# Handing the lines of a token to its expert and back: by products on TensorE instead of through DRAM

## The diff under test

The lines no longer go through DRAM. Each item's input is made on TensorE as a product of a one-hot choice matrix (which token sits in which slot, with the token's norm factor) and the tokens, while the item before runs, and VectorE turns it. An item's output is given back by a product with the turned choice matrix, which carries the gate weights, and VectorE adds the result to a running total, while the next item runs. The output is stored from that total in four pieces. The table of places is made by GpSimd and spread over the partitions by TensorE. The two small experts stand at items 1 and 4, and a third one, the last item, is computed for 64 slots as well.

```diff
-SMALL_AT = (1, 6)
+SMALL_AT = (1, 4)
+SMALLS = len(SMALL_AT) + 1
...
+MOST = E + (2 * T + SMALLS * SHIFT) // TILE
...
+BLOCKS = T // 32
...
-        job(("gather", n), 6 + n)
+        job(("xg", n), (5, 2)[n])
...
+        inner(("next", b), (5, 2)[b])
+    for n in range(4):
+        inner(("back", n), (0, 1, 3, 4)[n])
...
-        item_rows = nc.dram_tensor("item_rows", (E + 2 * T // TILE, TILE, D), F32, kind="Internal")
...
-        x_rows, item_x = area(4096, TT, D), area(8000, GROUPS, PIECE)
+        total = hT[:, :, :].rearrange("p c t -> p (c t)").rearrange("p (a d) -> p a d", a=TT)
...
-        yt = area(10258, GROUPS, PIECE)
...
+        yt = area(8000, GROUPS, PIECE)
...
+        turning = xn[:, :, :].rearrange("p c t -> p (c t)")[:, 0:BLOCKS * TILE].rearrange("p (k s) -> p k s", k=BLOCKS)
+        sel_back = xn[:, :, :].rearrange("p c t -> p (c t)")[:, BLOCKS * TILE:2 * BLOCKS * TILE].rearrange("p (a k t) -> p a k t", a=GROUPS, k=BLOCKS)
+        by_item = area(7540, TT, 2, ITEMS)
...
+        by_slot = area(9536, BLOCKS, 2, ITEMS)
...
-            evacuated(sp, ("down", 3))
-            for n in range(E + 2 * T // TILE):
-                sp.dma_start(item_rows.ap()[n], hT[0:TILE, 0:KC // 2, :].rearrange("p c t -> p (c t)")).then_inc(rows_set, 16)
...
-            for tt in range(TT):
-                sp.wait_ge(combined, tt + 1)
-                sp.dma_start(out[0, P * tt:P * tt + P, :], acc[:, tt, :]).then_inc(stored, 16)
-            sp.wait_ge(stored, 16 * TT)
+            for h in range(2):
+                sp.wait_ge(combined, 2 * h + 2)
+                for tt in range(TT):
+                    v = slice(512 * h, 512 * h + 512)
+                    sp.dma_start(out[0, P * tt:P * tt + P, v], total[:, tt, v]).then_inc(stored, 16)
+            sp.wait_ge(stored, 16 * 2 * TT)
...
-            pool.wait_ge(tok_rstd_ready, 1)
-            for tt in range(TT):
-                pool.tensor_scalar(x_rows[:, tt, :], acc[:, tt, :], tok_rstd[:, tt:tt + 1], None, ALU.mult).then_inc(x_rows_ready, 1)
...
-            turn_rows = (first_row, second_row, third_row)
...
-            everything = item_rows.ap().rearrange("i p d -> (i p) d")
-            pool.wait_ge(x_rows_ready, TT)
...
             for tt in range(TT):
-                for a in range(2):
-                    pool.indirect_dma_start(everything, bass.IndirectOffsetOnAxis(row_at[:, tt, a:a + 1], 0), x_rows[:, tt, :],
-                                            None).then_inc(x_scattered, 16)
+                picked(by_item[:, tt, 0, :], cand_pos[:, tt, :, :].rearrange("p n e -> p (n e)"))
             pool.wait_ge(top_sig, 2)
...
-            pool.wait_ge(x_scattered, 16 * 2 * TT)
-
-            def load_rows(i, src):
-                pool.wait_ge(x_ready, i + 1)
-                for n in range(4):
-                    pool.dma_start(item_x[32 * n:32 * n + 32, :, :],
-                                   src[:, :, PIECE * n:PIECE * n + PIECE].rearrange("o (a t) d -> t (o a) d", t=32)).then_inc(item_x_in, 16)
-
-            def keep_rows(i):
-                for n in range(2):
-                    b, k = bank_count(("y", n), i)
-                    pool.wait_ge(bank_free[b], k + 1)
-                rows_i = item_rows.ap()[bass.ds(i, 1)]
-                for n in range(4):
-                    pool.dma_start(rows_i[:, :, PIECE * n:PIECE * n + PIECE].rearrange("o (a t) d -> t (o a) d", t=32),
-                                   yt[32 * n:32 * n + 32, :, :]).then_inc(rows_kept, 16)
-                pool.wait_ge(rows_kept, i * 64 + 64)
-                pool.tensor_tensor(spare, spare, spare, ALU.add).then_inc(rows_free, 1)
-
-            def rows_again(a):
-                for tt in range(TT):
-                    pool.indirect_dma_start(picked_rows[tt][a], None, everything,
-                                            bass.IndirectOffsetOnAxis(row_at[:, tt, a:a + 1], 0)).then_inc(rows_back[2 * tt + a], 16)
-
-            with pool.Fori(0, n_before_last) as i:
-                load_rows(i, item_rows.ap()[bass.ds(i + 1, 1)])
-                keep_rows(i)
-            pool.wait_ge(row_index, 2)
-            load_rows(n_before_last, item_rows.ap()[bass.ds(n_before_last - 1, 1)])
-            rows_again(0)
-            keep_rows(n_before_last)
-            rows_again(1)
...
+            link(pool.tensor_tensor(weight_hit, oh, tw[:, :, 1:3].unsqueeze(3).to_broadcast([P, TT, 2, E]), ALU.mult))
+            link(pool.tensor_tensor(expert_w, weight_hit[:, :, 0, :], weight_hit[:, :, 1, :], ALU.add))
+            link(pool.tensor_copy(cand_w, expert_w.unsqueeze(2).to_broadcast(by_turn)))
+            for tt in range(TT):
+                picked(by_item[:, tt, 1, :], cand_w[:, tt, :, :].rearrange("p n e -> p (n e)"), placed if tt == TT - 1 else None)
...
-            act.wait_ge(small_loaded, 16 * 8)
-            for n in range(2):
-                filled(act, ("gather", n))
-                for m in range(4):
-                    c = 4 * n + m
-                    last = act.activation(XT[:, :, c, :], ps[:, 6 + n, TILE * m:TILE * m + TILE].rearrange("p (a t) -> p a t", a=GROUPS),
-                                          ACT.Copy, scale=x_gain[:, c:c + 1])
-                last.then_inc(bank_free[6 + n], 1)
-            act.activation(x_mark, eps[:, :], ACT.Copy).then_inc(x_ready, 1)
...
+            def item_acts(i, small):
+
                 for j in range(TILES):
                     if j:
                         act.wait_ge(hidden_turned, i * TILES + j)
-                    else:
-                        act.wait_ge(x_scattered, 16 * 2 * TT)
...
-                    if n == 0:
-                        kept(act, i)
-                    groups = slice(0, 2) if n == 0 else slice(2, GROUPS)
-                    act.activation(yt[:, groups, :], ps[:, b, 0:PIECE * (2 - n)].rearrange("p (a d) -> p a d", d=PIECE), ACT.Copy).then_inc(bank_free[b], 1)
+                    v = ps[:, b, 0:PIECE * (2 - n)].rearrange("p (a d) -> p a d", d=PIECE)
+                    if n == 0 and small:
+                        act.activation(yt[:, 1:2, :], v[:, 1:2, :], ACT.Copy).then_inc(bank_free[b], 1)
+                    else:
+                        act.activation(yt[:, 2 * n:min(2 * n + 2, GROUPS), :], v, ACT.Copy).then_inc(bank_free[b], 1)
...
+            item_acts(0, False)
...
+            n_last = act.value_load(route[0:1, ITEMS + 1:ITEMS + 2], min_val=E - 1, max_val=MOST - 1)
+            with act.Fori(1, n_last) as i:
+                item_acts(i, False)
+            with act.Fori(n_last, n_items) as i:
+                item_acts(i, True)
...
-            dve.wait_ge(rows_set, 16 * (E + 2 * T // TILE))
...
-                dve.tensor_scalar(sel[:, tt, :], K("slots"), pos[:, tt, 0:1], tok_rstd[:, tt:tt + 1], ALU.is_equal, ALU.mult).then_inc(sel_ready, 1)
+                last = dve.tensor_scalar(sel[:, tt, :], K("slots"), pos[:, tt, 0:1], tok_rstd[:, tt:tt + 1], ALU.is_equal, ALU.mult)
+                if tt == TT - 1:
+                    last.then_inc(sel_ready, 1)
...
             link(dve.scalar_tensor_tensor(size_key, cnt, -float(E), K("late"), ALU.mult, ALU.subtract))
             link(dve.max(size_order, size_key))
-            for n in range(len(SMALL_AT)):
+            for n in range(SMALLS):
                 link(dve.tensor_scalar(small_ones[:, n, :], size_key, size_order[:, n:n + 1], None, ALU.is_equal))
             link(dve.tensor_tensor(small_any, small_ones[:, 0, :], small_ones[:, 1, :], ALU.add))
+            for n in range(2, SMALLS):
+                link(dve.tensor_tensor(small_any, small_any, small_ones[:, n, :], ALU.add))
+
...
+            def input_ready(names):
+
+                (b0, n0), (b1, n1) = names
+                for a in range(GROUPS):
+                    b = (b0, b1)[a // 2]
+                    if a % 2 == 0:
+                        dve.wait_ge(bank_full[b], (n0, n1)[a // 2] + 1)
+                    at = PIECE * (a % 2)
+                    last = dve.transpose(XT[:, a, :, :], ps[:, b, at:at + PIECE].rearrange("p (f c) -> p c f", f=32))
+                    if a == 1:
+                        last.then_inc(bank_free[b0], 1)
+                last.then_inc(bank_free[b1], 1)
+                dve.wait_ge(bank_free[b0], n0 + 1)
+                dve.wait_ge(bank_free[b1], n1 + 1)
+                dve.tensor_tensor(XT, XT, x_gain[:, :].unsqueeze(1).unsqueeze(3).to_broadcast([P, GROUPS, KC, 32]), ALU.mult).then_inc(x_ready, 1)
+
+            dve.wait_ge(small_loaded, 16 * 8)
+            input_ready([J[("xg", n)] for n in range(2)])
             link(dve.tensor_scalar(others, small_any, -1.0, 1.0, ALU.mult, ALU.add))
...
-            dve.tensor_copy(route[:, ITEMS + 1:ITEMS + 2], cnt[:, 0:1])
-            dve.tensor_copy(route[:, ITEMS:ITEMS + 1], incl[:, TURNS * E - 1:TURNS * E]).then_inc(counted, 1)
+            link(dve.tensor_copy(n_all, incl[:, TURNS * E - 1:TURNS * E]))
```

(239 more changed lines are left out.)

9 lines of the change are left out of this document (3 added, 6 removed).

## The program it belongs to

```python
def moe_swiglu(xn, w_router, w_gu, w_down):
    logits = (xn @ w_router).astype(jnp.float32)
    top_v, top_i = lax.top_k(logits, TOP_K)               # TOP_K = 2
    top_w = jax.nn.softmax(top_v, axis=-1)
    gates = jnp.sum(jax.nn.one_hot(top_i, N_EXPERTS, dtype=jnp.float32) * top_w[..., None], axis=-2)
    out = jnp.zeros(xn.shape, jnp.float32)
    for e in range(N_EXPERTS):                            # 8
        out = out + gates[..., e:e + 1] * swiglu(xn, w_gu[e], w_down[e]).astype(jnp.float32)
    return out.astype(xn.dtype)
...
hn = rmsnorm(h, norm_ffn_g[l])
h = h + moe_swiglu(hn, moe_router[l // 2], moe_w_gu[l // 2], moe_w_down[l // 2])
```

## Where the time went without the edit

| | before |
|---|---|
| median of 3 runs | 1420.04 us |
| profiled execution, its own time | 1419.06 us |
| its span | 1417.4 us |
| TensorE busy | 1322.3 us, 93% |
| VectorE busy | 431.1 us, 30% |
| DMA, mean over the span | 319 GB/s |
| chain that ended last | PE 54%, SyncE's queue 22%, DMA 16% |
| item lines loaded by GpSimd's queue | 32 transfers of 96.0 KB |
| item lines stored by GpSimd's queue | 32 transfers of 96.0 KB |
| last two indirect fetches issued | from 1406.62 us |

### One profiled run, no edit

One profiled execution on the slowest core, in us unless ns is written; L12 is line 12 of the kernel. 1 busy time (PEld: TensorE's weight loads), 2 busy tenths in 40 slices (PEclk: granted clock), 3 DMA queues, 4 the chain that ended last, 5 costly groups with the idle time before them and its releaser, 6 DMA issues.

```text
span 1417.4 us, 34248 instructions
## 1 busy us (share of the span) xinstructions
PE 1322.3 (93%) x15202; PEld 804.8 (57%) x15202; DVE 431.1 (30%) x633; ACT 307.8 (22%) x500; POOL 148.5 (10%) x223
## 2 busy tenths in 40 slices
PE   7999999999998899999889999999999998778995
PEld 7999999998985583344233453353453443222343
DVE  6986565556458730111011010010110110110120
ACT  6735534444457820000000000000000000000000
POOL 0500100000304705001000000001001001001001
PEclk9999999999998989999999999999999999999998
DMA  9853365555958167999999999999999999999994
GB/s 275 266 178 120 124 220 188 184 178 161 191 181 305 34 254 298 399 418 401 418 418 400 418 417 399 419 417 398 419 418 400 418 418 401 419 418 396 419 403 146
DMA packets 132297, 451.96 MB, mean 319 GB/s; under 512 B 12563, under 2 KB 74236, under 8 KB 132162
## 3 DMA queue, kind: packets, MB, share of 16 engines
q1 hardware_dynamic: 126386, 435.11, 79.5%
q0 software_dynamic: 5600, 14.62, 4.2%
q10 hardware_dynamic: 176, 0.14, 0.0%
HBM read 436.47 MB, written 11.80 MB: 316 GB/s over the span
## 4 chain that ended last, share of the span: by engine, by line
PE 54%; SPq 22%; DMA 16%; DVE 3%; issue 3%; ACT 2%; POOL 1%; POOLq 0%; ACTq 0%; DVEq 0%
PE ps L1721 53%; SPq L729 15%; SPq L726 7%; DMA more<-in_moe_w_gu 5%; DMA ring<-in_moe_w_down 3%; DMA arena<-in_moe_w_gu 2%; DMA ring<-in_moe_w_gu 2%; DMA more<-in_moe_w_down 2%; DVE arena L1544 1%; DVE arena L1547 1%; DMA ring<-in_a_w_in 1%; ACT x_hi L975 1%; POOL arena L837 0%; DMA xn<-item_rows,arena 0%; SPq L614 0%
## 5 line engine op out<-in xcount | busy, mean ns | idle before, releaser
L1721 PE MATMUL ps<-ring,arena 128*32 128x448 f32 (+3 forms) x2844 | 283.0, 520 | 14.9 <-DMA ring<-in_moe_w_gu 13.1
L1721 PE MATMUL ps<-more,arena 128*32 128x256 f32 (+1 forms) x3612 | 280.3, 460 | 12.7 <-DMA more<-in_moe_w_gu 7.0
L1690 DVE TENSOR_TENSOR arena<-arena,ps 128x448 f32<-128x448 f32 x48 | 29.8, 621 | 757.1 <-PE ps L1721 753.5
L1721 PEld LDWEIGHTS ps<-more,arena 128*32 128x32 f32 x3612 | 116.3, 110 | 166.1 <-issue 88.8
L1721 PEld LDWEIGHTS ps<-ring,arena 128*32 128x32 f32 (+1 forms) x2844 | 97.7, 111 | 184.1 <-issue 132.7
L535 DVE TENSOR_TENSOR w_lo<-ring,w_hi 128x2048 fp32r<-128x2048 f32 x66 | 151.3, 2295 | 77.2 <-ACT w_hi L529 77.1
L1721 PE MATMUL ps<-arena 128*32 128x448 f32 (+9 forms) x1768 | 152.1, 439 | 13.9 <-DMA arena<-in_moe_w_gu 8.4
L529 ACT ACTIVATE w_hi<-ring 128x2048 fp32r<-128x2048 f32 x66 | 125.7, 1910 | 94.1 <-PE ps L1721 88.2
L1721 PEld LDWEIGHTS ps<-arena 128*32 128x32 f32 (+4 forms) x1768 | 67.8, 124 | 87.6 <-issue 53.7
L1267 ACT ACTIVATE arena<-ps 128x448 f32<-128x448 f32 x48 | 25.9, 543 | 404.8 <-PE ps L1721 332.7
L1721 PE MATMUL ps<-x_hi,w_hi 128*128 128x256 f32 x672 | 94.4, 291 | 7.1 <-ACT x_hi L975 5.0
(11 more groups left out here) (291 smaller groups left out, 1240.2 us busy)
## 6 DMA issues: line engine op xcount, KB each, us to landing
ring<-in_moe_w_gu SPq DMA_DIRECT2D x112, 896.0 KB, 24.1
more<-in_moe_w_gu SPq DMA_DIRECT2D x80, 896.0 KB, 24.8
more<-in_moe_w_down SPq DMA_DIRECT2D x64, 896.0 KB, 24.1
arena<-in_moe_w_gu SPq DMA_DIRECT2D x40, 896.0 KB, 24.9
arena<-in_moe_w_down SPq DMA_DIRECT2D x32, 896.0 KB, 24.4
ring<-in_moe_w_down SPq DMA_DIRECT2D x32, 896.0 KB, 24.2
ring<-in_ffn_w_gu SPq DMA_DIRECT2D x22, 1024.0 KB, 5.0
silu_g<-in_moe_w_gu SPq DMA_DIRECT2D x24, 896.0 KB, 25.2
```

The costliest lines, as they stand in the source:

```text
L1690: dve.tensor_tensor(SU[:, a, :], SU[:, a, :], ps[:, b, 0:QUARTER], ALU.mult).then_inc(bank_free[b], 1)
L1721: return pe.matmul(o, w, x, start=start, stop=stop, **kw)
```

## On the chip

Faster: a run takes 3.0% less time than it did.

The kernel after takes 1376.33 us (median of 4 runs, 1375.29 to 1380.21) against 1419.9 us beside it: ratio 0.9698, 95% interval 0.9678 to 0.9719. It is 43.6 us faster; 1380 with a range of 1366 to 1398 had been forecast.

A forecast was written before the change was run, and what follows sets the result against it. The prediction took the weight stream as the bound, TensorE close behind; -27 us for the weights, -7 for the tail and a few us from the shorter last item made -40, so 1380 us, range 1366 to 1398.

The forecast's parts named there:

- Which engine sets the pace: Expert stage: the weights stay the bound, an item's 44 MB at 418 GB/s taking 105 us, with TensorE close behind.
- The price of the lines: Expert loop: an item's lines cost the weight stream 1.5 MB, or 3.6 us, per item.
- The term that was mis-sized: Weight stream: eight items' lines, with the scatter ahead of the loop, make about 27 us; last chunk 27 to 32 earlier.
- The sum of -40: Whole kernel: -27 for the weights, -7 for the tail and a few us from the shorter last item.
- few us from the shorter last item: End of the expert loop: the small last item follows close behind the last chunk, saving a few us.
- The products on TensorE: Expert loop: 24 products to take and 24 to give back add 5.5 us, making a full item about 114 us.
- Small items: Expert loop, items 1, 4 and 7: about 77 us of TensorE time each.
- The worry that the products which give lines back would not run side by side: Expert loop: if so, an item gains another 8 us and the saving shrinks to about 22 us.
- The lag is made up: Expert loop: the lag of two full items, some 18 us, fits into the 16 places and small items recover it.
- The tail: After the last expert: a product, four additions and a store take about 10 us instead of 17, saving 7.
- A ninth item: Expert loop: third smallest expert over 64 tokens reloads weights, about 105 us, time near 1480 us; slower overall had chance 0.08.

## Review

### Why the prediction was right

**The main cause: the weights of the eight experts arrive sooner, because the lines of the tokens no longer take time on the DMA engines.** The last weights landed at about 1395.5 us before and 1362.5 after. Put back into the new kernel, with nothing waiting for it, the lines' traffic cost 24 us (1400.44 us); cut from 96 KB to 1 KB a transfer in the old kernel, with its order and its waits left, it gave 27.4 us (1391.31 us). The change as a whole gave 43.6. The rest is a tail 7.9 us shorter, a TensorE 3 us closer behind the last chunk, and 5.5 us of the weights' earlier end whose split is open.

- *Which engine sets the pace.* The weights were taken as the bound, with TensorE close behind. Both hold. Leaving out a third of the last item in the old kernel gave only 2.6 us (1416.58 us): TensorE then waited for the last chunk, landing at 1396 in that run.
- *The price of the lines.* A stretch of 50 us with lines moved 404 GB/s, one without 418, and from the weights missing in it 3.6 us an item was worked out. Put back, a set (an item's store and its load) cost 3.4 us (24 us for seven). Its 0.79 MB alone would be 1.9 us at 418 GB/s, so the price had to be taken from the weights that the stretch lost, not from the lines' bytes. The Trainium skill, "DMA: Bandwidth & Descriptors", section "Issuing engines are not separate DMA queues", says that transfers started by ScalarE, SyncE or GpSimd run on the same 16 DMA engines and interleave. The trace agrees: the lines were on GpSimd's queue, the weights on SyncE's, and the total still fell to 404.
- *The term that was mis-sized.* The weights were to land 27 to 32 us earlier, and the sum took 27: eight items with lines were priced at about that, and that was to include the scatter, the writing of all tokens' lines to DRAM ahead of the loop. At 3.6 us an item, eight items alone would be 28.8; 27 us is the eight loads and the seven stores that lie ahead of the last weights. Nothing is left in it for the scatter, and the first two of the four fetches that bring the results back, which run in the last item's time, were not counted. The lines alone measured 27.5 us: with them cut, the weights ended at about 1368. In the new kernel they ended another 5.5 us earlier, 33 in all. Scatter, these two fetches, a first item that starts sooner and a shorter end of the stream all lie in these 5.5 us. None was taken out by itself, and two executions whose stream is the same up to the last item differed by as much as 1.2 MB at 1290 us, 2.9 us at 418 GB/s, so which of them counts stays open.
- *The term set too high.* The sum of -40 leaves 6 us for the "few us from the shorter last item"; TensorE's lag behind the last chunk fell from 5 to 2 us, so it was 3. With 6 us too few for the weights and 1 too few for the tail, the forecast of 1380 came within 3.7 us of 1376.33 partly because two errors pulled against each other. That closeness is luck; the mechanism is not.
- *The products on TensorE.* 5.5 us an item and a full item of about 114 us were forecast; 114.4 was measured (110.3 before, 108.4 with the lines cut, where it hardly waits). Small items were set a little low: 77 against some 80 to 83 of TensorE's time. The worry that the products which give lines back would not run side by side was empty: 64 of them took 7.8 us, 0.122 us each, against 0.114 for the others. The Trainium skill, "TensorE: Matmul & The Clock Gate", section "Why this matters for your kernels", says that products over few rows run at once if each lies in its own group of rows. The trace agrees: their 128 records of 384 ns each fit into those 7.8 us.
- *The lag is made up.* After two full items TensorE was behind, and the small item 4 shows the slack come back: of 50 us in it TensorE was busy for 43.5. The last two full items and the small one behind them took 319.5 us, 106.5 each, close to the 105 us of an item's weights. In the last item the lag matters most. Computed in full it cost 19.6 us (1396.29 us), because TensorE still had 21 us of products when the weights were there. So the third small expert is worth 2.6 us in the old kernel and 19.6 in the new.
- *The tail.* About 10 us in place of 17, so 7 saved, were forecast; it went from 17.1 to 9.2, so 7.9 were saved.
- *A ninth item.* A third smallest expert with more than 64 tokens would have brought one. It did not come: eight items ran.

The sum as the traces have it: the last weights land 33 us earlier, TensorE ends about 3 us closer behind them, and the tail is 8 us shorter, together the 43.9 us between the spans (1417.4 and 1373.5).

### What to carry to other kernels

Where one stream fills the DMA engines, price a small side transfer by what the stream loses in the stretches that hold it: here 404 against 418 GB/s, 3.4 to 3.6 us for 0.79 MB. Moving such work to a second engine that is nearly full as well pays in full only if that engine's lag is made up before the end, so look at what it still has to do when the last transfer lands (here 21 us or 2, by one group of 32 slots; with 21 us left, 19.6 of the 43.6 us were lost). What a part of a change is worth depends on the other parts: take it out of the new kernel, and add it to the old one.

### What the runs showed of the hardware

The end of the weight stream runs at half speed. In the new kernel the last transfer was issued at 1339.32 us and landed 23.4 us later, yet from 1352 to 1360 the DMA engines were busy for 0.49 to 0.53 of the time and moved 197 to 216 GB/s, against 418 to 419 in the middle of the loop; the kernel before shows the same (0.51 and 215 GB/s from 1392 to 1394). The share is a mean over the 16 engines: whether half of them were done or all of them half idle, it doesn't tell, and neither that nor the reason was tried.
